# Wider convolution steps, an earlier split of x, and one stacked fp32r product of gates and b_down

## The chip, the cores and the metric

The kernel runs on one core of a Trainium2 chip. The metric is the device time of one execution in microseconds (us), as a median of runs. One core has five engines that run side by side and wait for each other with semaphores: TensorE (PE; its weight loads are listed as PEld), VectorE (DVE), ScalarE (ACT), GpSimd (POOL) and SyncE (SP), which here only issues DMAs.

## What is computed

One layer of an encoder, in float32, for 2048 tokens of width 1024 with 16 meta tokens put ahead of them:

```python
n = rms_norm(h, norm1_g)                       # h = [meta ; x], 2064 rows
proj = n @ w_in                                # 1024 x 1792: q 512, k 128, v 128, u 1024
attn = windowed_attention(rms_norm(q), rms_norm(k), v, attn_sink)
# conv_group(u): GLU, depthwise convolution with 31 taps over the rows, LayerNorm, silu
hc = a * sigmoid(g)                            # a, g: the halves of u, 512 channels each
hc = depthwise_conv(hc, dw_w, 31 taps, padding 15) + dw_b
conv = silu(layer_norm(hc))
h = h + concat(attn, conv) @ w_out
t = rms_norm(h, norm2_g)
# moe: 32 experts, the best 4 of each token
logits = t @ router_w + router_b;  gates = softmax(top 4)
y = act(t[tok] @ w_gate_up + b_gate_up) @ w_down + b_down[expert]
h = h + segment_sum(y * gates, tok)            # the meta rows are dropped at the end
```

The term of `b_down` is taken out of the expert passes: for each token it is the row of gates (32 values, four of them not zero) times the matrix `b_down` (32 x 1024).

## The kernel before

The program is a row of blocks, one behind the other, each with its own code on every engine. All order is written out by hand and kept by semaphores; an engine works off its own list in order.

**project** (lines 193 to 600) handles the 16 meta rows as iteration 0 and then 256 tokens in each of the iterations 1 to 8. PE's list in an iteration is: q, k and v of the first 128 rows (`qkv(0)`), the transposes of the next x rows, a quarter of u (`u(0)`), `qkv(1)`, transposes of q and k, `u(1)`, transposes of x, `u(2)`, transposes, `u(3)`. `qkv(1)` may start only when DVE has taken q and k of `qkv(0)` out of PSUM, which is the end of `norm_heads(0)`. DVE's list has `scale_rows` and `norm_heads` twice each and `glu` four times, and the convolution fills the space between them: `convolve(count)` issues that many of the iteration's steps. A step is one tap of one of four channel groups (`CC` = 4, `TAPS` = 31, so 124 steps), over 256 columns (`PAIR`). Tap 0 is a `tensor_scalar` (line 185), every other tap a `scalar_tensor_tensor` that multiplies, adds and writes back (line 191), which waits for the step of the tap before it. Iteration n convolves the columns of iteration n - 2, so seven iterations, n = 2 to 8, have steps. DVE runs n = 2 to 5 in a loop of two trips of two iterations (`dve.Fori`), and n = 6 to 8 straight.

**attend** (lines 603 to 906) works through 64 units (16 blocks of 128 queries, 4 pairs of heads). In each unit DVE takes the maximum of the scores (`soft`), a reciprocal, in every second unit a product (`store`), and two steps of what is left of the convolution (lines 901 to 911): the last 272 columns, again 124 steps, spread over 62 units. POOL copies the next block's q, k and v from time to time.

**conv_norm** applies LayerNorm and silu to the convolution's result and splits `w_out` into a high and a low fp32r part.

**route** (lines 1097 to 1444) has a pipeline over 16 tiles of 128 tokens. PE's list in a slot i is `project_left(i)`, `ranks(i - 2)`, `turn(i - 1)`, `biases(i - 2)`, `project_right(i)`, `router(i - 1)`. `biases` (line 1338) is the product of gates and `b_down`, two fp32 matmuls with 32 rows. It needs the transposed gates: DVE makes `gate` (line 1408) and increments `picked`, PE waits for `picked` ahead of `ranks` and transposes the gates there (line 1330), ACT copies them out of PSUM (line 1275). PE also waits for the residual sum (DVE, line 1367) before it starts `project_left`, since both use the same PSUM banks.

**plan** turns the counts into a table of passes. **experts** (lines 1570 to 1985) runs the passes. Weights come in pieces of 1 MB into three raw buffers; ACT writes the high part of a piece (`high`), DVE the low part (`low`); two pieces are one chunk, six chunks one pass. The x rows of a pass are gathered by POOL, transposed by PE in six parts (`turn`, line 1840) through two PSUM banks, and split by ACT (`x_high`, line 1783) and DVE (`x_low`, line 1917). A turn waits until DVE has taken the turn two before it. PE's first product of a pass (line 1861) waits for chunk 0 and all six parts of x. In the prologue of the block, ahead of pass 0, both ACT and DVE have the two chunks 0 and 1 (four pieces) and then the six parts of x in their lists.

## Time and profile before

| | us |
|---|---|
| median of 3 runs (3686.64 to 3689.46) | 3687.57 |
| the profiled execution | 3688.14 |
| its span in the profile | 3685.6 |
| PE busy | 3495.2 (95%) |
| DVE busy | 2333.9 (63%) |
| ACT busy | 1543.0 (42%) |
| POOL busy | 807.0 (22%) |

All times below are on the span's own scale, which begins at 0 and ends at 3685.6. project lasts until 509.4, attend until about 772.9, conv_norm until 848.9, route until 1144.7, plan until 1163, and experts from there to the end. A row of the timeline has the start, the length, the engine, the line, the operation, output and inputs, the count (neighbouring instructions merged), and in brackets how long the engine was idle before it and what ended that.

### The profile page before, as it was taken

The page shows a single profiled execution, that of the slowest core. Times are in us where ns is not written, and L with a number is a line of the kernel's source. Part 1 is how long each engine was busy: PE and PEld are TensorE (multiplying, and loading weights), DVE is VectorE, ACT ScalarE, POOL GpSimd, SP SyncE. Part 2 cuts the span into 40 slices and gives each one's busy share as a digit, 9 for nine tenths or more (in the row PEclk, how much of TensorE's full clock was granted, in tenths as well). Part 3 has the DMA queues.
Part 4 walks back from the last instruction along what each step waited for, and adds up shares of the span by engine and source line. Part 5 has one row for each costly group of instructions (what it writes and reads, how often), then busy time and mean ns, then how long its engine had stood idle before and what let it go on. Part 6 is the DMA issues. An engine that isn't in the chain of part 4 may idle for free.

```text
span 3685.6 us, 62478 instructions
## 1 busy us (share of the span) xinstructions
PE 3495.2 (95%) x22114; PEld 3055.6 (83%) x22114; DVE 2333.9 (63%) x3458; ACT 1543.0 (42%) x2160; POOL 807.0 (22%) x772
## 2 busy tenths in 40 slices
PE   7989979977993999999999999999999999999998
PEld 5766756645772999999999999999999999999997
DVE  2799986654554555555555565566567666676675
ACT  2222226663442333334444444444444445445454
POOL 0000012222221222222222222222222222222222
PEclk7999989988995999999999999999999999999999
DMA  3000000012223455555566666566766767777666
GB/s 111 23 19 17 6 24 0 0 49 72 92 100 117 143 150 158 163 162 173 172 184 185 183 190 188 175 208 203 227 202 209 227 217 221 212 228 224 204 216 200
DMA packets 385138, 539.45 MB, mean 146 GB/s; under 512 B 22210, under 2 KB 288451, under 8 KB 384996
## 3 DMA queue, kind: packets, MB, share of 16 engines
q1 hardware_dynamic: 356372, 454.56, 37.4%
q0 software_dynamic: 25712, 82.50, 9.8%
q8 instruction: 75, 1.23, 0.1%
q10 hardware_dynamic: 2944, 0.88, 0.1%
q14 instruction: 35, 0.29, 0.0%
HBM read 478.48 MB, written 59.38 MB: 146 GB/s over the span
## 4 chain that ended last, share of the span: by engine, by line
PE 67%; DMA 0%; DVE 0%; issue 0%; ACT 0%; SPq 0%; ACTq 0%
PE experts_gu_ps L1862 14%; PE experts_gu_ps L1861 14%; PE experts_gu_ps L1863 14%; PE experts_dn_ps L1877 8%; PE experts_dn_ps L1875 8%; PE experts_dn_ps L1876 8%; PE experts_xt_ps L1840 2%; DMA experts_raw<-in_w_gate_up 0%; DVE experts_wl L1909 0%; ACT experts_wh L1777 0%; DVE experts_xl L1917 0%; ACT experts_xh L1783 0%; SPq L1678 0%; SPq L1570 0%; SPq L1574 0%
## 5 line engine op out<-in xcount | busy, mean ns | idle before, releaser
L1861 PE MATMUL experts_gu_ps<-experts_xh,experts_wh 128*128 128x256 f32 (+12 forms) x4096 | 1185.9, 290 | 8.1 <-issue 6.5
L1862 PE MATMUL experts_gu_ps<-experts_xl,experts_wh 128*128 128x256 f32 (+12 forms) x4096 | 1186.4, 290 | 0.2 <-issue 0.2
L1863 PE MATMUL experts_gu_ps<-experts_xh,experts_wl 128*128 128x256 f32 (+12 forms) x4096 | 1185.5, 289 | 0.0
L1909 DVE TENSOR_TENSOR experts_wl<-experts_raw,experts_wh 128x2048 fp32r<-128x2048 f32 x388 | 1011.7, 2614 | 201.3 <-ACT experts_wh L1777 201.3
L1861 PEld LDWEIGHTS experts_gu_ps<-experts_xh,experts_wh 128*128 128x128 f32 x4096 | 779.5, 190 | 10.9 <-issue 9.9
L1862 PEld LDWEIGHTS experts_gu_ps<-experts_xl,experts_wh 128*128 128x128 f32 x4096 | 779.9, 190 | 1.4 <-issue 0.3
L1863 PEld LDWEIGHTS experts_gu_ps<-experts_xh,experts_wl 128*128 128x128 f32 x4096 | 779.6, 190 | 0.3 <-issue 0.3
L1777 ACT ACTIVATE experts_wh<-experts_raw 128x2048 fp32r<-128x2048 f32 x388 | 740.4, 1908 | 18.5 <-DMA experts_raw<-in_w_gate_up 18.0
L1942 DVE TENSOR_SCALAR experts_g_act<-experts_gu_ps,bias_gu 128x256 f32<-128x256 f32 (+1 forms) x256 | 137.9, 539 | 642.4 <-PE experts_gu_ps L1863 642.4
L1875 PE MATMUL experts_dn_ps<-experts_wh,experts_ah 128*128 128x512 f32 x1232 | 491.4, 399 | 0.0
L1877 PE MATMUL experts_dn_ps<-experts_wh,experts_al 128*128 128x512 f32 x1232 | 481.8, 391 | 0.0
L1805 ACT ACTIVATE experts_sg<-experts_g_act 128x256 f32<-128x256 f32 (+1 forms) x256 | 118.2, 462 | 867.4 <-DVE experts_g_act L1942 867.4
L1876 PE MATMUL experts_dn_ps<-experts_wl,experts_ah 128*128 128x512 f32 x1232 | 480.1, 390 | 0.0
L1727 POOL TENSOR_TENSOR experts_sg<-experts_g_act,experts_sg 128x256 f32<-128x256 f32 (+1 forms) x256 | 245.8, 960 | 927.8 <-ACT experts_sg L1805 803.7
L191 DVE SCALAR_TENSOR_TENSOR conv<-hc,taps,conv (+2 forms) x960 | 400.9, 491 | 5.5 <-issue 1.2
L1752 POOL DMA_INDIRECT out<-experts_y_rows,experts_kept x77 | 122.2, 1587 | 818.3 <-ACT experts_y_rows L1822 799.4
L1877 PEld LDWEIGHTS experts_dn_ps<-experts_wh,experts_al 128*128 128x128 f32 x1232 | 231.1, 188 | 50.1
L1876 PEld LDWEIGHTS experts_dn_ps<-experts_wl,experts_ah 128*128 128x128 f32 x1232 | 231.8, 188 | 45.5
L1875 PEld LDWEIGHTS experts_dn_ps<-experts_wh,experts_ah 128*128 128x128 f32 x1232 | 231.5, 188 | 44.4
L1822 ACT ACTIVATE experts_y_rows<-experts_dn_ps,experts_kept 128x512 f32<-128x512 f32 x154 | 106.1, 689 | 384.7 <-PE experts_dn_ps L1877 384.7
L459 PE MATMUL project_u_ps<-project_xT,project_w_in 128*128 128x256 f32 (+1 forms) x1152 | 249.3, 374 | 0.0
L459 PEld LDWEIGHTS project_u_ps<-project_xT,project_w_in 128*128 128x128 f32 x1152 | 215.3, 200 | 25.0
(230 smaller groups left out, 3688.3 us busy)
## 6 DMA issues: line engine op xcount, KB each, us to landing
experts_raw<-in_w_gate_up SPq DMA_DIRECT2D x520, 512.0 KB, 4.4
experts_raw<-in_w_down SPq DMA_DIRECT2D x256, 512.0 KB, 4.7
project_x_rows<-in_x SPq DMA_DIRECT2D x16, 512.0 KB, 3.5
route_x_t<-in_x SPq DMA_DIRECT2D x16, 512.0 KB, 3.9
hn_rows<-route_hn SPq DMA_DIRECT2D x16, 512.0 KB, 2.8
out<-route_h2b SPq DMA_DIRECT2D x16, 512.0 KB, 2.9
project_w_in<-in_w_in SPq DMA_DIRECT2D x8, 896.0 KB, 12.2
conv_norm_w_raw<-in_w_out SPq DMA_DIRECT2D x2, 1024.0 KB, 11.1
```

The source lines that it names most:

```text
L191: return k.nc.vector.scalar_tensor_tensor(out=k.conv[:, c, ds(first, width)], in0=k.hc[:, c, ds(first + (1 + t), width)], scalar=k.taps[:, ...
L459: mm = nc.tensor.matmul(u_ps[:, c, half, 0:cols], w_in[:, kk, first:first + P], xT[par][:, kk, 0:cols], start=kk == 0, stop=kk == KD - 1)
L1727: pool.tensor_tensor(sg[f % 2][:, 0:width], g_act[f % 2][:, 0:width], sg[f % 2][:, 0:width], ALU.mult).then_inc(gs_ready, 1)
L1777: nc.scalar.activation(wh[c % 3][:, part * 4:part * 4 + 4, :], raw[of][:, :, :], ACT.Copy) \
L1861: nc.tensor.matmul(o, h[:, kk, at], xh[:, kk, 0:width], start=kk == 0, stop=False)
L1862: nc.tensor.matmul(o, h[:, kk, at], xl[:, kk, 0:width], start=False, stop=False)
L1863: mm = nc.tensor.matmul(o, lo[:, kk, at], xh[:, kk, 0:width], start=False, stop=kk == KD - 1)
L1875: nc.tensor.matmul(o, ah[:, f, at], h[:, f, :], start=f == 0, stop=False)
L1876: nc.tensor.matmul(o, ah[:, f, at], lo[:, f, :], start=False, stop=False)
L1877: mm = nc.tensor.matmul(o, al[:, f, at], h[:, f, :], start=False, stop=f == F - 1)
L1909: nc.vector.tensor_tensor(wl[c % 3][:, ks, :], raw[(2 * c + part) % 3][:, :, :], wh[c % 3][:, ks, :].bitcast(F32), ALU.subtract) \
L1942: nc.vector.tensor_scalar(g_act[f % 2][:, 0:width], gu_ps[:, f % 2, 0, 0:width], bias_gu[:, f, ds(e, 1)], LIMIT, ALU.add, ALU.min) \
```

## The change

Three edits, which don't touch each other's blocks.

1. The convolution in project runs in steps of 512 columns. A group of 512 columns is worked off over two iterations, 62 steps in each, by n = 3 and 4, 5 and 6, 7 and 8; iteration 2 has none. That leaves 528 columns for attend, whose 124 steps stay 124 and get that width. DVE's loop has n = 3 to 6, and n = 2, 7 and 8 stand outside.
2. In the prologue of experts, ACT and DVE have the six parts of x right behind chunk 0, and chunk 1 after them.
3. In route the gates and `b_down` are each split into a high and a low fp32r part and stacked: 96 rows (gate high, gate low, gate high) against (b high, b high, b low). `biases` stays two matmuls with 512 columns, now fp32r and 96 rows deep. DVE gets three small instructions behind `gate` in each tile, of which the last now increments `picked`; `b_down` is loaded three times instead of once, and split once by ACT and DVE at tile 1.

```diff
-                def iteration(n, par, w):
+                def iteration(n, par, w, group=None):
...
                     steps = [(t, c) for t in range(TAPS) for c in range(CC)]
-                    if isinstance(n, int) and n < 2:
+                    if group is None:
                         steps = []
+                    else:
+                        steps = steps[:len(steps) // 2] if par == 1 else steps[len(steps) // 2:]
...
                         for t, c in steps[:count]:
                             if t == 0:
-                                ins = conv_start(k, c, (n - 2) * PAIR, PAIR)
+                                ins = conv_start(k, c, group * (2 * PAIR), 2 * PAIR)
                             else:
 
-                                dve.wait_ge(conv_step, (n - 2) * (CC * TAPS) + (CC * (t - 1) + c + 1))
-                                ins = conv_add(k, c, t, (n - 2) * PAIR, PAIR)
+                                dve.wait_ge(conv_step, group * (CC * TAPS) + (CC * (t - 1) + c + 1))
+                                ins = conv_add(k, c, t, group * (2 * PAIR), 2 * PAIR)
                             ins.then_inc(conv_step, 1)
...
-                        convolve(4)
+                        convolve(2)
...
-                    if steps:
+                    if steps and par == 1:
 
                         dve.wait_ge(glu_done, CC * n)
-                    convolve(8)
+                    convolve(4)
...
-                    convolve(20)
+                    convolve(10)
...
-                    convolve(12)
...
                         scale_rows(n + 2, 0)
-                    convolve(28)
+                    convolve(14)
...
-                    convolve(8)
+                    convolve(4)
                     glu(0)
                     glu(1)
-                    convolve(20)
+                    convolve(10)
                     glu(2)
-                    convolve(20)
+                    convolve(10)
                     glu(3)
...
-                LOOPED = (LAST - 3) // 2
+                LOOPED = (LAST - 4) // 2
...
+                iteration(2, 0, P)
                 start = chain.n
                 with dve.Fori(0, LOOPED) as pair:
                     for i in range(2):
                         chain.begin((pair * 2 + i) * per + start)
-                        iteration(pair * 2 + (i + 2), i, P)
+                        iteration(pair * 2 + (i + 3), 1 - i, P, pair)
                         assert chain.n == per
                 chain.begin(2 * LOOPED * per + start)
-                for n in range(2 + 2 * LOOPED, ITERS):
-                    iteration(n, n % 2, P)
+                for n in range(3 + 2 * LOOPED, ITERS):
+                    iteration(n, n % 2, P, (n - 3) // 2)
...
-                    t, first, width = b * 2 + (i // 2 + 1), SEQ - 2 * P, 2 * P + META
+                    t, first, width = b * 2 + (i // 2 + 1), SEQ - 4 * P, 4 * P + META
...
-        b_down = sb("b_down", [EXPERTS, D])
+        b_raw = sb("b_raw", [3 * EXPERTS, D])
+        b_parts = sb("b_parts", [3 * EXPERTS, D], F32R)
...
-        gateT = sb("gateT", [EXPERTS, P])
+        gate_parts = two("gate_parts", [P, 3 * EXPERTS], F32R)
+        gateT = sb("gateT", [3 * EXPERTS, P], F32R)
...
-                act.dma_start(b_down[:, :], a["b_down"][0]).then_inc(small_loaded, 16)
+                for n in range(3):
+                    act.dma_start(b_raw[n * EXPERTS:(n + 1) * EXPERTS, :], a["b_down"][0]).then_inc(small_loaded, 16)
 
                 def split_high(t, par, m):
 
+                    if isinstance(t, int) and t == 1:
+                        act.wait_ge(small_loaded, 96)
+                        nc.scalar.activation(b_parts[:, :], b_raw[:, :], ACT.Copy).then_inc(bias_high, 1)
...
-                    nc.scalar.activation(gateT[:, :], lg_ps[0:EXPERTS, P:2 * P], ACT.Copy).then_inc(gateT_ready, 1)
...
-                        pe.wait_ge(small_loaded, 64)
+                        pe.wait_ge(small_loaded, 96)
...
-                    nc.tensor.transpose(lg_ps[0:EXPERTS, P:2 * P], gate[par][:, :], k.ident[:, :]) \
+                    nc.tensor.transpose(lg_ps[0:3 * EXPERTS, P:2 * P], gate_parts[par][:, :].bitcast(F32), k.ident[:, :]) \
                       .then_inc(rank_ready, 1)
 
                 def biases(t, par, m):
                     pe.wait_ge(gateT_ready, t + 1)
+                    if isinstance(t, int) and t == 0:
+                        pe.wait_ge(bias_split, 1)
                     wait(pe, h2b_ready, t)
 
                     for half in range(2):
                         mm = nc.tensor.matmul(gb_ps[:, half * 512:(half + 1) * 512], gateT[:, :],
-                                              b_down[:, half * 512:(half + 1) * 512], start=True, stop=True)
+                                              b_parts[:, half * 512:(half + 1) * 512], start=True, stop=True)
                     mm.then_inc(bias_ready, 1)
...
+                    if isinstance(t, int) and t == 1:
+                        dve.wait_ge(bias_high, 1)
+                        low = slice(2 * EXPERTS, 3 * EXPERTS)
+                        nc.vector.tensor_tensor(b_parts[low, :], b_raw[low, :], b_parts[low, :].bitcast(F32),
+                                                ALU.subtract).then_inc(bias_split, 1)
...
-                        dve.wait_ge(small_loaded, 64)
+                        dve.wait_ge(small_loaded, 96)
...
-                    nc.vector.tensor_reduce(gate[par][:, :], weighted[:, :, :].rearrange("p j e -> p e j"),
-                                            AX_X, ALU.add).then_inc(picked, 1)
+                    choose.after(nc.vector.tensor_reduce(gate[par][:, :], weighted[:, :, :].rearrange("p j e -> p e j"),
+                                                         AX_X, ALU.add))
+                    nc.vector.tensor_copy(gate_parts[par][:, 2 * EXPERTS:], gate[par][:, :])
+                    choose.after(nc.vector.tensor_copy(gate_parts[par][:, 0:EXPERTS], gate[par][:, :]))
+                    nc.vector.tensor_tensor(gate_parts[par][:, EXPERTS:2 * EXPERTS], gate[par][:, :],
+                                            gate_parts[par][:, 0:EXPERTS].bitcast(F32), ALU.subtract).then_inc(picked, 1)
                     assert choose.n == CHOOSE, choose.n
...
                 for c in range(LEAD):
                     for part in range(2):
                         high(0, c, part, PT)
-                for q in range(FULL):
-                    x_high(0, q, PT)
+                    if c == 0:
+                        for q in range(FULL):
+                            x_high(0, q, PT)
...
-                for q in range(FULL):
-                    x_low(0, q, PT)
+                    if c == 0:
+                        for q in range(FULL):
+                            x_low(0, q, PT)
```

What that does to the lists of the engines is shown at three places. The first is DVE's list in project, in the body of the loop, ahead of the first `scale_rows` (lines 499, 500), where the four instructions of tap 0 have been issued: before, and then in the change. `REGISTER_ALU` and `ISA` rows are the waits and their arithmetic.

```order
L518 REGISTER_ALU
L191 ISA
L191 SCALAR_TENSOR_TENSOR conv<-hc,taps,conv 128x256
L498 ISA
L499 RECIPROCAL project_small<-project_small 128x1
L94 ISA
L500 TENSOR_SCALAR project_x_rows<-project_x_rows,project_small 128x1024
```

```order
L185 ISA
L185 TENSOR_SCALAR conv<-hc,taps,tap_bias 128x512
L498 ISA
L499 RECIPROCAL project_small<-project_small 128x1
L94 ISA
L500 TENSOR_SCALAR project_x_rows<-project_x_rows,project_small 128x1024
```

Before, four steps of tap 1 (the last one shown) stood between tap 0 and the reciprocal. Now the reciprocal follows tap 0: each `convolve` issues half as many steps, each twice as wide.

The second is DVE's list in the loop of route, from the end of `weigh_top` to the first instruction of `put_rows`, before and then in the change.

```order
L1403 TENSOR_SCALAR route_powers<-route_powers,route_inverse 128x4
L94 REGISTER_ALU
L1405 TENSOR_TENSOR route_weighted<-route_mask,route_powers 128x128
L94 REGISTER_ALU
L1408 TENSOR_REDUCE route_gate<-route_weighted 128x32
L1415 TENSOR_TENSOR route_rank_all<-route_rk_ps,count 128x32
```

```order
L1423 TENSOR_TENSOR route_weighted<-route_mask,route_powers 128x128
L94 REGISTER_ALU
L1426 TENSOR_REDUCE route_gate<-route_weighted 128x32
L94 REGISTER_ALU
L1428 CAST route_gate_parts<-route_gate 128x32
L1429 CAST route_gate_parts<-route_gate 128x32
L94 REGISTER_ALU
L1430 TENSOR_TENSOR route_gate_parts<-route_gate,route_gate_parts 128x32
L1437 TENSOR_TENSOR route_rank_all<-route_rk_ps,count 128x32
```

PE's wait for `picked` ends with the last of the three new instructions, no longer with the reduction.

The third is ACT's list in the prologue of experts, before and then in the change; DVE's has the same order with its low parts.

```order
L1788 ACT_TABLE_LOAD
L1788 ACTIVATE experts_warm<-eps 128x1
L1777 ACTIVATE experts_wh<-experts_raw 128x2048 x4
L1783 ACTIVATE experts_xh<-experts_xt_ps 128x4x128 x6
L1570 TENSOR_LOAD tab
```

```order
L1810 ACTIVATE experts_warm<-eps 128x1
L1799 ACTIVATE experts_wh<-experts_raw 128x2048 x2
L1805 ACTIVATE experts_xh<-experts_xt_ps 128x4x128 x6
L1799 ACTIVATE experts_wh<-experts_raw 128x2048 x2
L1592 TENSOR_LOAD tab
```

The six parts of x moved ahead of the two pieces of chunk 1.

## Rows read from the trace of the kernel before

**Rows 1.** Stretches: length; PE, PEld, DVE, ACT, POOL busy; PE clock; DMA share; GB/s

```profile
120.00:509.00 389.00, 363.02 (x1509) 273.49 (x1507) 384.81 (x974) 85.36 (x183) 0.00 (x0) 0.98 0.04 14
...
1194.00:3685.00 2491.00, 2473.15 (x16600) 2316.94 (x16599) 1540.55 (x1562) 1110.91 (x1204) 634.72 (x474) 1.00 0.63 193
```

**Rows 2.** Timeline of project, PE (columns as told above)

```profile
119.13 7.03 PE L443 MATMUL project_q_ps<-project_w_in,project_xT 128*128 128x512 f32 x16
...
129.45 1.04 PE L429 MATMUL project_tp<-ident,project_x_rows 128*128 128x128 f32 x8
...
170.25 7.03 PE L443 MATMUL project_q_ps<-project_w_in,project_xT 128*128 128x512 f32 x16
...
249.47 9.95 PE L443 MATMUL project_q_ps<-project_w_in,project_xT 128*128 128x512 f32 x16 [6.88 <-issue]
```

**Rows 3.** Timeline of project, DVE

```profile
120.38 1.38 DVE L185 TENSOR_SCALAR conv<-hc,taps,tap_bias  x4 [0.21 <-DVE hc L548]
...
159.28 8.00 DVE L191 SCALAR_TENSOR_TENSOR conv<-hc,taps,conv  x20
...
235.57 1.67 DVE L191 SCALAR_TENSOR_TENSOR conv<-hc,taps,conv  x4 [1.03 <-issue]
...
509.01 0.42 DVE L548 TENSOR_TENSOR hc<-project_u_ps,project_sig 128x256 f32<-128x256 f32 x1
```

**Rows 4.** Groups by line and shape, DVE: count, busy us, mean ns of one, idle before

```profile
L191 DVE SCALAR_TENSOR_TENSOR conv<-hc,taps,conv 128x256 f32<-128x256 f32 x360 | 144.5, 480 | 0.0
...
L1376 DVE SCALAR_TENSOR_TENSOR route_hn<-route_h,route_rstd,route_g 128x1024 f32<-128x1024 f32 x16 | 20.6, 1285 | 1.1
```

**Rows 5.** Timeline of attend, DVE, some units in its middle

```profile
607.00 0.99 DVE L877 TENSOR_REDUCE attend_top<-attend_s_ps 128x2 f32<-128x800 f32 x1 [1.09 <-PE attend_s_ps L775]
...
610.85 0.99 DVE L877 TENSOR_REDUCE attend_top<-attend_s_ps 128x2 f32<-128x800 f32 x1 [1.14 <-PE attend_s_ps L775]
...
616.20 1.27 DVE L191 SCALAR_TENSOR_TENSOR conv<-hc,taps,conv 128x272 f32<-128x272 f32 x2
```

**Rows 6.** Timeline of attend, DVE in its first unit

```profile
525.03 0.91 DVE L191 SCALAR_TENSOR_TENSOR conv<-hc,taps,conv 128x272 f32<-128x272 f32 x2
```

**Rows 7.** Timeline of route, PE and DVE around one tile's gates

```profile
967.49 0.38 DVE L1408 TENSOR_REDUCE route_gate<-route_weighted 128x32 f32<-128x128 f32 x1
...
967.92 0.41 PE L1326 MATMUL route_rk_ps<-route_chosen,route_before 128*128 128x32 f32 x2
...
968.93 0.19 DVE L1416 TENSOR_TENSOR count<-route_rk_ps,count 128x32 f32<-128x32 f32 x1
...
969.47 1.98 PE L1338 MATMUL route_gb_ps<-route_b_down,route_gateT 32*128 32x512 f32 x4
...
971.38 0.50 PE L1288 MATMUL route_op_ps<-w_high,route_mixed_high 128*128 128x512 f32 x1
...
971.72 0.39 PE L1289 MATMUL route_op_ps<-w_low,route_mixed_high 128*128 128x512 f32 x1
971.95 0.39 PE L1290 MATMUL route_op_ps<-w_high,route_mixed_low 128*128 128x512 f32 x1
```

**Rows 8.** Timeline of route's start, ACT's queue: the one load of b_down

```profile
850.43 0.45 ACTq L1244 DMA_DIRECT2D route_b_down<-in_b_down  x1
```

**Rows 9.** Timeline of route's end: the gates' product of tile 14

```profile
1118.39 3.78 PE L1338 MATMUL route_gb_ps<-route_b_down,route_gateT 32*128 32x512 f32 x4
1118.50 1.02 ACT L1265 ACTIVATE route_hnT<-route_tp_ps 128x1024 f32<-128x1024 f32 x1 [1.44 <-PE route_tp_ps L1307]
```

**Rows 10.** Timeline of the prologue of experts

```profile
1175.61 1.97 PE L1840 MATMUL experts_xt_ps<-ident,experts_xs 128*128 128x128 f32 x8 [41.49 <-DMA experts_xs<-hn_rows,experts_index]
...
1184.38 1.07 ACT L1783 ACTIVATE experts_xh<-experts_xt_ps 128x512 fp32r<-128x512 f32 x2
...
1187.54 1.94 PE L1840 MATMUL experts_xt_ps<-ident,experts_xs 128*128 128x128 f32 x8 [9.96 <-DVE experts_xl L1917]
...
1193.67 0.68 PE L1861 MATMUL experts_gu_ps<-experts_xh,experts_wh 128*128 128x384 f32 x1 [1.59 <-DVE experts_xl L1917]
```

More of the change, by code:

```diff
@@ L549, in glu @@
                                                 ALU.mult).then_inc(glu_done, 1)
[L551 removed]
+                    if steps and par == 1:
                         dve.wait_ge(glu_done, CC * n)
[L554 removed]
+                    convolve(4)
                     if has(n, 1):
                         scale_rows(n + 1, 1)
[L557 removed]
+                    convolve(10)
                     norm_heads(0)
[L559 removed]
+                    convolve(6)
                     if has(n, 2):
                         scale_rows(n + 2, 0)
[L562 removed]
+                    convolve(14)
                     norm_heads(1)
[L564 removed]
+                    convolve(4)
                     glu(0)
                     glu(1)
[L567 removed]
+                    convolve(10)
                     glu(2)
[L569 removed]
+                    convolve(10)
                     glu(3)
@@ L1185, in route @@
         bias_ready = sem("bias_ready")
+        bias_high = sem("bias_high")
+        bias_split = sem("bias_split")
         h2b_ready = sem("h2b_ready")
@@ L1274, in copy_gates @@
                     wait(act, bias_ready, t)
-                    nc.scalar.activation(gateT[:, :], lg_ps[0:EXPERTS, P:2 * P], ACT.Copy).then_inc(gateT_ready, 1)
+                    nc.scalar.activation(gateT[:, :], lg_ps[0:3 * EXPERTS, P:2 * P], ACT.Copy).then_inc(gateT_ready, 1)
                 pipeline(act, TILES, [(3, copy_gates), (2, copy_turned), (0, split_high), (1, square),
@@ L1348, in _ @@
                 norm, choose, put = Chain(dve, chain0), Chain(dve, chain1), Chain(dve, chain2)
-                CHOOSE, PUT = 7, 5
+                CHOOSE, PUT = 9, 5
                 dve.wait_ge(made, 3)
```

## The prediction

> **What bounds the kernel now.** I read the stretches first. From 1194 us on, the expert passes, PE is busy for 2473 of 2491 us at the full clock [rows 1]: that stage is at TensorE's bound, and no part of the change takes work from it. So the change can only let this stage begin earlier, and the question in every earlier block is which engine ends it. In project (120 to 509) DVE is busy for 384.8 of 389 us, PE for 363.0 [rows 1], and the timeline shows the same: DVE has no idle time behind its steps, while PE stands still ahead of a product of q, once for 6.88 us, after which its first products run slower, 16 of them in 9.95 us where 7.03 is the rule [rows 2]. In attend the reverse holds: DVE waits about 1.1 us for each unit's scores [rows 5]. In route PE's list has no gap, but the gates arrive just as PE comes for them: the reduction ends at 967.49 + 0.38 = 967.87 and PE's `ranks` starts at 967.92 [rows 7]. In the prologue of experts PE waits 9.96 us for DVE between its transposes [rows 10].
>
> **The step of 512 columns.** Twenty steps take 8.00 us, 0.40 from one to the next, while one alone lasts 0.48 [rows 3, 4]. The same operation on 1024 columns lasts 1.285 us [rows 4], so a column costs (1.285 - 0.480) / 768 = 1.05 ns, and 256 more of them 0.268. The new step should come every 0.40 + 0.27 = 0.67 us and last 0.75. The ends: 0.53 (columns alone, no fixed part) and 0.75 (no overlap between neighbours). I take 0.67, since the overlap is there in all rows of this line. Two steps of 256 cost 0.80, one of 512 costs 0.67.
>
> **Project.** DVE needs 120.38 to 509.43 us, 389.05 for seven iterations, so 55.6 each [rows 3]. Of that, 124 steps take 49.2 (four of tap 0 in 1.38, 120 at 0.40), the rest is 6.4. Afterwards an iteration has 62 steps, 41.5, plus 6.4, so 47.9 us. PE without waits: its product of q starts at 119.13 in iteration 2 and at 170.25 in iteration 3, 51.12 us later, with no pause in between [rows 2]. So PE becomes the bound. I followed one iteration on both lists, counted from PE's start. DVE finishes the last `glu` of the iteration before at about 1.05, does 4 steps, a `scale_rows` (0.9) and 10 steps, and is at `norm_heads(0)` at 11.3; the squares arrive at about 11.1. Sums, two steps and the products (3.1) end at 14.4. PE comes to `qkv(1)`, which waits for them, at 18.1. Slack 3.7. `norm_heads(1)` has 10 us of slack. The last `glu` ends 1.0 behind PE's last product. DVE's loop pays at its jump back: 1.03 us ahead of the fifth instruction behind it [rows 3]. With up to twice that ahead of the first, an estimate, it is 3.1 us at most, which the 3.7 cover. If that cover is gone, each jump costs its rest once. PE's seven iterations then take 7 x 51.12, less 1.7 in the last, which has none of the two groups of eight transposes (1.04 alone, less where they overlap) [rows 2]: 119.13 + 357.8 - 1.7 = 475.2, and 1.0 for the sigmoid and the last `glu`: 476.2 instead of 509.43. **-33.2 us.**
>
> **Attend.** 120 steps grow by 0.27 us, 32 us of DVE work. A unit takes 610.85 - 607.00 = 3.85 us, of which DVE is idle for about 1.1 [rows 5]; two wider steps take 0.54 of that. Where POOL copies at the same time, two steps last 1.27 instead of 0.91 [rows 5, 6]; the copies go on for some 0.5 us more than the steps, so I add up to 0.3 there, in one unit of four. Still below the idle time, and PE sets the end. The beginning has no such cover: DVE goes without a pause through the four steps of tap 0, two more steps (0.91) and the next maximum, and PE's scores of unit 3 wait for the exponentials that follow from it [rows 6]. There tap 0 costs 4 x 0.13 more and the two steps 0.54. **+1.1 us**, between 0 and 4.
>
> **Route.** The gates' product takes PE from 969.47 to 971.38, 1.91 us for four fp32 records, and the first product behind it 0.34 to the next, where fp32r products otherwise come every 0.23 [rows 7]. Two fp32r products of the same 512 columns: 0.34 + 0.23 = 0.57, and the 0.34 behind them becomes 0.23. Saved 1.45 per tile; the ends are 0 (no faster than fp32) and 1.5. Against it stand three small DVE instructions behind the reduction: the second overlaps the first, the third waits for both. One on 32 columns lasts 0.19 [rows 7], so I take 0.1 + 0.2 + 0.19 = 0.49 us, with ends of 0.3 and 1.1. Since only 0.05 us lie between the reduction's end and the start of `ranks` [rows 7], all of it is PE's wait. The other chain through that place (residual, squares, two table loads, exponentials) stays as it is, and so does ACT's copy of the gates, covered by the transposes ahead of `biases`. Net 0.96 per tile, 14 tiles: -13.4. At the end the clock is at half: tile 14's product lasts 3.78, and `router(15)` behind it could start when ACT's copy of hnT is done, at 1118.50 + 1.02 = 1119.52 [rows 9], 2.6 us before the product ends. With 0.49 lost twice, -1.6. At the start ACT's queue issues two more loads of 0.45 each ahead of its first split [rows 8]: +1.0. The split of `b_down` itself (about 1 us on ACT and 1 on DVE, at tile 1) lies under PE's first tile, which lasts 13 us, as does the landing of the loads. **-14.0 us.**
>
> **Prologue of experts.** The first two turns end at 1177.6 [rows 10]. ACT has finished chunk 0 by then, but turns to chunk 1 and starts on x only at 1184.38; the third turn starts at 1187.54 and the first product at 1193.67, 6.1 us after it [rows 10]. With x first, the first part is split (0.6 + 0.7) by 1178.1, the third turn starts at 1178.2, and the product 6.1 later, at 1184.3. Chunk 1 then follows: ACT's two pieces until about 1187.2, DVE's until 1190. PE needs it at the end of chunk 0, 96 products or some 18 us after its start, at 1202. The two weight loads that wait for chunk 1's low parts are issued 3 to 4 us later than before, and are wanted at 1202 and 1210. **-9.4 us**, between -8 and -10.5.
>
> **Sum.** -33.2 + 1.1 - 14.0 - 9.4 = -55.5. The profiled execution took 3688.14 us, 2.5 more than its span and 0.6 more than the median of the runs; it becomes 3632.6, the median 3687.57 - 55.5 = 3632.1, rounded to 3632. Conv_norm, plan and the passes keep their lengths.
>
> **A rule against it.** The rows show starts 0.40 apart at a length of 0.48 [rows 3, 4]. The Trainium skill, "VectorE: DVE Perf Modes", section "The DRAIN you can't avoid", says that the next instruction does not start until the pipe has emptied. By that a step would cost its whole length. This case's trace differs at 256 columns; at 512 no row shows it.
>
> **The rivals.**
> (a) The new step costs its whole length, 0.75. Then a DVE iteration is 62 x 0.75 + 6.4 = 52.9 us, more than PE's 51.1, and DVE stays the bound by 1.8 in six iterations and loses the last iteration's 1.7: 12 us are lost, 3644. The rows speak against it. 7%.
> (b) PE still waits at `qkv(1)`, by 1 to 2 us in each of six iterations, as it did for 2 to 7 before, because DVE comes late to `norm_heads(0)`. Costs 6 to 12, 3638 to 3644. Against it: 3.7 us of slack. 10%.
> (c) Route gains nothing: the split of the gates costs as much as the product saves (1.1 and 1.45, or fp32r at 96 rows is slow). 3641 to 3646. 7%.
> (d) Attend turns to DVE: where the wider steps meet POOL's copies they are held longer than the 1.1 us, and the chain to PE loses it. 60 units by 0.2: +12, 3644. 6%.
> (e) Slower than before: the 512-column step costs 0.87 us or more, by a stall between neighbours that grows with the width. Six iterations at 0.87 take 6 x (62 x 0.87 + 6.4) = 362 us, with the 51 of iteration 2 project is 24 us longer than before, and that eats the 22 of the other parts; from there on it is slower, at 0.89 it is 3697. All rows of the operation, the 1.285 at 1024 columns above all, speak against it. 2%.
> (f) The change does not do what it says: the product is not on PE's path, or x is not what the first product waits for. Both are: PE has no gap in route, and the trace names DVE's x part as what ended the wait [rows 10]. Included in (c).
>
> **How the numbers follow.** Forecast 68%, at 3632 with 3625 to 3638 as its own range (a few slots of route have more slack than the one shown, which can give 2 us; the handovers can take some). 80% needs (b) and half of the others: 3622 to 3645. A measurement of this kernel can tell 0.2%, 7 us, from no change. Faster by more than that: all but (e) and mishaps, 0.97; within it 0.01; slower 0.02.
>
> **What would show it.** In the profile of the changed kernel: steps of 512 columns every 0.66 to 0.67 us; DVE idle ahead of each `glu` and PE without a wait ahead of q, with project's end at about 476; attend as long as before plus 1; a wait of PE of some 0.5 us ahead of `ranks`, and gb products of 0.57 together; first expert product 9 us sooner after the prologue's begin. Wrong would be: PE waits at q, a step above 0.72, or a unit of attend longer than 3.85.

## The result, and the profile after it

Before 3687.36 us (median of 4 runs, 3686.64 to 3689.46), after **3620.14 us** (median of 4, 3617.39 to 3621.84): a ratio of 0.9816, with an interval from 0.98 to 0.9832. That is 67.2 us less, where 55.5 were forecast. The profiled execution went from 3688.14 to 3617.39, its span from 3685.6 to 3615.8.

I cut both spans at the same seven places, by the start of the first product of each stage.

| stage, us | before | after | difference | forecast |
| --- | --- | --- | --- | --- |
| start to iteration 2 of project | 119.13 | 114.38 | -4.75 | 0 |
| iteration 2 to attend's first product | 400.36 | 367.15 | -33.21 | -33.2 |
| attend | 253.96 | 255.01 | +1.05 | +1.1 |
| conv_norm and route's first split | 79.66 | 79.86 | +0.20 | +1.0 |
| route's first product to the prologue | 322.50 | 306.02 | -16.48 | -15.0 |
| prologue | 18.06 | 8.74 | -9.32 | -9.4 |
| passes | 2491.93 | 2484.64 | -7.29 | 0 |

(The forecast's -14.0 for route held +1.0 at its start.) Project, attend and the prologue came out as foreseen. What is missing from the forecast is 4.75 before iteration 2, 7.3 in the passes, in neither of which the change touches anything, 1.5 in route, and 0.8 ahead of route's first product.

**Project.** The stretches of project's body and of the passes in the changed kernel:

```profile
114.00:471.00 357.00, 356.60 (x1513) 272.42 (x1511) 290.46 (x478) 85.76 (x184) 0.00 (x0) 1.00 0.05 15
1131.00:3615.00 2484.00, 2471.60 (x16600) 2316.49 (x16600) 1544.75 (x1564) 1114.00 (x1206) 636.14 (x474) 1.00 0.64 195
```

Against [rows 1] PE and DVE have changed places: PE busy for 356.6 of 357 us, DVE for 290. PE's timeline:

```profile
165.50 7.03 PE L443 MATMUL project_q_ps<-project_w_in,project_xT 128*128 128x512 f32 x16
...
216.61 7.03 PE L443 MATMUL project_q_ps<-project_w_in,project_xT 128*128 128x512 f32 x16
```

The products of q start 51.12 apart, without a pause, and so in all seven iterations (the last at 421.07). DVE's timeline shows the idle time that was to come:

```profile
304.67 6.71 DVE L191 SCALAR_TENSOR_TENSOR conv<-hc,taps,conv  x10
312.11 0.42 DVE L550 TENSOR_TENSOR hc<-project_u_ps,project_sig 128x256 f32 x1 [0.74 <-ACT project_sig L386]
...
471.05 0.42 DVE L550 TENSOR_TENSOR hc<-project_u_ps,project_sig 128x256 f32<-128x256 f32 x1 [0.36 <-ACT project_sig L386]
```

Ten steps in 6.71 us are 0.66 to 0.67 from one to the next. Their length is in the groups by line and shape:

```profile
L191 DVE SCALAR_TENSOR_TENSOR conv<-hc,taps,conv 128x528 f32<-128x528 f32 x120 | 94.7, 830 | 4.6 <-issue 0.2
L191 DVE SCALAR_TENSOR_TENSOR conv<-hc,taps,conv 128x512 f32<-128x512 f32 x120 | 80.6, 745 | 0.0
```

Length 0.745, start to start 0.67: both terms as worked out. Rival (a), 3644, falls. The Trainium skill, "VectorE: DVE Perf Modes", section "The DRAIN you can't avoid", says that an operation starts only when the pipe has emptied, and in the same paragraph that one which is not held starts earlier. The rows at 512 columns, like those at 256, agree with the second sentence, which the forecast left out: 0.67 from start to start at a length of 0.745.

**Attend.** The start-up pays. PE's scores of unit 3, before and after:

```profile
528.38 0.94 PE L771 MATMUL attend_s_ps<-attend_k_band,attend_q_block 64*128 64x400 f32 x4 [0.66 <-ACT attend_probs L831]
```

```profile
491.47 0.94 PE L774 MATMUL attend_s_ps<-attend_k_band,attend_q_block 64*128 64x400 f32 x4 [1.24 <-ACT attend_probs L834]
```

They start 8.89 us after attend's first product before and 9.94 after, and that is the whole 1.05. DVE's chain sets it: from its first maximum (522.59 and 484.63) to these scores 5.79 us pass before and 6.84 after. PE's wait grows by only 0.58 of that, since PE also works more slowly ahead of it in the second execution (its scores of unit 2 take 1.24 us instead of 0.94). In the middle DVE's idle time shrinks but remains:

```profile
554.70 0.99 DVE L880 TENSOR_REDUCE attend_top<-attend_s_ps 128x2 f32<-128x800 f32 x1 [0.58 <-PE attend_s_ps L778]
...
558.55 0.99 DVE L880 TENSOR_REDUCE attend_top<-attend_s_ps 128x2 f32<-128x800 f32 x1 [0.60 <-PE attend_s_ps L778]
```

A unit lasts 3.85 as in [rows 5], and DVE idles for 0.58 where it was 1.1: the two steps took 0.5 of it.

**Route.** One slot in the changed kernel, DVE first, then PE (compare [rows 7]):

```profile
926.31 0.38 DVE L1426 TENSOR_REDUCE route_gate<-route_weighted 128x32 f32<-128x128 f32 x1
926.73 0.18 DVE L1428 CAST route_gate_parts<-route_gate 128x32 fp32r<-128x32 f32 x1
926.82 0.17 DVE L1429 CAST route_gate_parts<-route_gate 128x32 fp32r<-128x32 f32 x1
927.03 0.19 DVE L1430 TENSOR_TENSOR route_gate_parts<-route_gate,route_gate_parts 128x32 fp32r<-128x32 f32 x1
```

```profile
927.27 0.41 PE L1337 MATMUL route_rk_ps<-route_chosen,route_before 128*128 128x32 f32 x2 [0.39 <-DVE route_gate_parts L1430]
...
927.87 1.04 PE L1318 MATMUL route_tp_ps<-ident,route_hn 128*128 128x128 f32 x8
928.66 0.72 PE L1351 MATMUL route_gb_ps<-route_b_parts,route_gateT 96*128 96x512 f32 x2
929.22 0.39 PE L1299 MATMUL route_op_ps<-w_high,route_mixed_high 128*128 128x512 f32 x1
```

The product takes 928.66 to 929.22, 0.56 us. A slot is 15.33 us where it was 16.41, 1.08 less and not 0.96. From the start of `ranks` to that of the product 1.39 us pass, 1.55 before: behind the transposes the fp32r product starts 0.16 sooner than the fp32 one did (why is not shown), and the forecast had counted only what follows the product. The wait costs 0.54, not 0.49.

**Prologue.** The rows that answer to [rows 10]:

```profile
1122.42 1.97 PE L1863 MATMUL experts_xt_ps<-ident,experts_xs 128*128 128x128 f32 x8 [43.08 <-DMA experts_xs<-hn_rows,experts_index]
...
1125.04 1.94 PE L1863 MATMUL experts_xt_ps<-ident,experts_xs 128*128 128x128 f32 x8 [0.65 <-DVE experts_xl L1940]
...
1131.16 0.69 PE L1884 MATMUL experts_gu_ps<-experts_xh,experts_wh 128*128 128x384 f32 x1 [1.59 <-DVE experts_xl L1940]
```

The wait of 9.96 ahead of the third turn is now 0.65, and from that turn to the first product 6.12 us pass, 6.13 before.

**The passes.** What PE waited for in them, by the view of waits, first before (from 1200), then after (from 1160):

```profile
PE experts_gu_ps L1861 <- issue: 6.5, 5, 2.2
PE experts_gu_ps L1862 <- issue: 0.2, 1, 0.2
```

```profile
PE experts_gu_ps L1884 <- issue: 1.3, 1, 1.3
```

The timeline of before has four of these stops, each at the first gate/up product of a pass:

```profile
2045.12 0.39 PE L1861 MATMUL experts_gu_ps<-experts_xh,experts_wh 128*128 128x288 f32 x1 [1.35 <-issue]
...
3002.70 0.36 PE L1861 MATMUL experts_gu_ps<-experts_xh,experts_wh 128*128 128x224 f32 x1 [1.36 <-issue]
...
3203.91 0.36 PE L1861 MATMUL experts_gu_ps<-experts_xh,experts_wh 128*128 128x208 f32 x1 [1.37 <-issue]
...
3472.37 0.35 PE L1861 MATMUL experts_gu_ps<-experts_xh,experts_wh 128*128 128x192 f32 x1 [2.15 <-issue]
```

After has one:

```profile
1622.91 0.41 PE L1884 MATMUL experts_gu_ps<-experts_xh,experts_wh 128*128 128x320 f32 x1 [1.35 <-issue]
```

Counted from the prologue these are passes 10, 23, 26 and 30 of 32 before, and pass 6 after. Each of them is the first pass of a new width (288 columns after 304, and so on), and PE's program has a loop of its own per width. So a stop lies where PE goes on to a loop that it has not run yet, though not at each of the 12 changes of width. (Idle times inside a pass, up to 1.0 us, are not counted as stops here.) Behind the longest stop the clock falls for a moment (0.58 in 3474 to 3478):

```profile
3474.00:3478.00 4.00, 4.00 (x24) 4.00 (x22) 1.13 (x1) 0.00 (x0) 0.00 (x0) 0.58 1.06 256
```

and that pass lasts 68.3 us where its neighbours last 66.5.

### The profile page after: what moved, and what is told of

Same layout as the page of the kernel before. It is cut to its first block, busy times and chain, and to the rows that moved or that the text cites. A ratio compares the mean times of both kernels' runs of the same rounds, so it can differ in the third digit from the quotient of the medians.

```text
span 3615.8 us, 61501 instructions
## 1 busy us (share of the span) xinstructions
PE 3456.6 (96%) x22082; PEld 3045.9 (84%) x22082; DVE 2279.0 (63%) x3011; ACT 1544.4 (43%) x2161; POOL 828.0 (23%) x772
## 4 chain that ended last, share of the span: by engine, by line
PE 68%; DMA 0%; DVE 0%; issue 0%; ACTq 0%; ACT 0%; POOLq 0%
PE experts_gu_ps L1885 14%; PE experts_gu_ps L1886 14%; PE experts_gu_ps L1884 14%; PE experts_dn_ps L1900 8%; PE experts_dn_ps L1898 8%; PE experts_dn_ps L1899 8%; PE experts_xt_ps L1863 2%; DMA experts_xs<-hn_rows,experts_index 0%; DMA experts_index<-slot_list 0%; DVE experts_wl L1932 0%; ACTq L1687 0%; DVE experts_xl L1940 0%; ACT experts_xh L1805 0%; POOLq L1600 0%; POOLq L1730 0%
## 5 line engine op out<-in xcount | busy, mean ns | idle before, releaser
L191 DVE SCALAR_TENSOR_TENSOR conv<-hc,taps,conv (+2 forms) x480 | 337.1, 766 | 4.6 <-issue 0.2
```

The costliest lines, as they stand in the source:

```text
L191: return k.nc.vector.scalar_tensor_tensor(out=k.conv[:, c, ds(first, width)], in0=k.hc[:, c, ds(first + (1 + t), width)], scalar=k.taps[:, ...
```

## The experiments

**Theory after the comparison:** the parts the change touches are worth 58 us; the start of project differs by chance; the stops in the passes depend on something that the change moved. **Rivals:** the convolution's new form shortens the start; the other prologue, which moved loads, took the stops away; the stops are chance.

### One part at a time, and before again

Each of the first three is the kernel before with one part of the diff (its hunks in project and attend; in route; in the prologue). The fourth is unchanged.

> The kernel before with the convolution steps of 512 columns alone (project, and 528 in attend). Stages of the changed kernel give project from its iteration 2 on 33.2 us shorter and attend 1.05 longer: 32.2 less. Theory: the 4.75 us that project's first two iterations were shorter, and 7.3 of the passes, are chance between executions, so the median falls by 32, to about 3655, within 3, and the product of q in iteration 2 starts anywhere between 114 and 120. Rival: the convolution's new form itself shortens the start of project (its start is at 114.4 again) and the time falls by 37 to 44.

Measured 3656.49 (3651.96 to 3661.83), ratio 0.9914 (0.9898 to 0.9931).

> The kernel before with the gates' product alone changed. By the stages of the changed kernel: 0.2 later at route's start, 1.08 less in each of 14 slots, 1.4 less at the end: 16.3 us less, the median at about 3671. By the forecast's own term: 14.0 less, 3673.5. Rival: the start of project is earlier by 4.75 here too, though nothing in it is changed, then the start depends on the program as a whole or on chance, not on the steps.

Measured 3667.12 (3659.59 to 3668.99), ratio 0.9949 (0.9932 to 0.9965): 4 less than its own stage gives.

> The kernel before with x ahead of chunk 1 in the prologue of experts alone. From the end of plan to the first product 9.3 us less. Theory: the median falls by 9.3, to 3678. Rival: the passes' stalls at their jumps back (6.7 us of PE idle before, 1.35 in the changed kernel) went because of this part, which moved the loads that run beside them; then the time falls by 14 to 17, to 3671 to 3674, and PE's idle time in the passes is below 2 us.

Measured 3673.32 (3669.99 to 3684.77), ratio 0.9971 (0.9955 to 0.9987). More than 9.3, though 9.3 is inside the interval.

> The kernel before, unchanged, profiled a second time. Theory: the start of iteration 2 (119.13 us the first time) and PE's idle time inside the passes (6.7 us the first time) vary between executions by several us, and come out otherwise here. Rival: they belong to the program, and 119.1 and 6.7 come again within 0.3 us.

Measured 3685.57 (3682.8 to 3688.84), ratio 0.9997. By stages:

| us | iteration 2 starts | project | attend | route | prologue | passes | stops at passes |
| --- | --- | --- | --- | --- | --- | --- | --- |
| steps only | 117.45 | 367.15 | 255.22 | 323.53 | 17.59 | 2498.25 | 10, 23, 26, 30 |
| route only | 111.84 | 400.16 | 253.95 | 305.01 | 17.66 | 2488.89 | 6 |
| prologue only | 112.02 | 400.00 | 254.51 | 323.08 | 8.74 | 2492.45 | 10, 23, 26, 30 |
| before again | 117.74 | 400.01 | 253.97 | 323.88 | 17.94 | 2490.69 | 10, 23, 26, 30 |

Three things follow. Each part gives its own stage what it gave in the whole change. The start of project lies anywhere between 112 and 119 in programs whose start is the same. And the stops are not chance: they stand at the same four passes in all profiles without route's part, and go to pass 6 with that part alone, which is over before the first pass begins. The rivals on the convolution and the prologue fall.

The start is TensorE's clock. It falls to half while PE goes on without a pause, and comes back 7 to 8 us later in one execution than in the other. Windows of before, then of "prologue only" (the clock is the third number from the end):

```profile
36.00:40.00 4.00, 4.00 (x20) 2.98 (x20) 0.63 (x3) 1.44 (x3) 0.00 (x0) 0.59 0.31 119
48.00:52.00 4.00, 4.00 (x21) 4.00 (x21) 0.17 (x1) 0.76 (x3) 0.00 (x0) 0.50 0.00 0
64.00:68.00 4.00, 4.00 (x10) 2.45 (x11) 0.17 (x1) 2.66 (x5) 0.00 (x0) 0.50 0.02 6
```

```profile
36.00:40.00 4.00, 4.00 (x25) 2.43 (x26) 0.92 (x2) 1.44 (x3) 0.00 (x0) 1.00 0.17 68
48.00:52.00 4.00, 4.00 (x20) 3.92 (x20) 0.00 (x0) 0.17 (x1) 0.00 (x0) 0.50 0.13 52
64.00:68.00 4.00, 4.00 (x12) 1.82 (x11) 0.00 (x0) 0.00 (x0) 0.00 (x0) 1.00 0.00 0
```

All 18 profiles bear this out. PE is busy for 35.00 of the 35 us from 36 to 71 in each. Where the mean granted clock of that stretch is 0.76, iteration 2 starts at 111.8 to 112.1; at 0.71, 114.4 to 115.0; at 0.66, 115.6; at 0.61, 117.4 to 117.7; at 0.56, 118.7 to 119.1. What makes the clock differ from one execution to the next is not shown.

### The changed kernel again, without route, and with its code moved

> The changed kernel, unchanged, profiled again and timed in more rounds. Theory: its stages from iteration 2 of project to the first expert product come again within 0.5 us (project 367.15, attend 255.01, conv_norm 79.86, route 306.0, prologue 8.74); iteration 2 starts anywhere between 111 and 120 (114.38 before); and the passes again show one stop of PE of 1.35 us, at the jump to the sixth pass, with 2484 to 2486 us in all. Rival: the stops in the passes are chance too, and stand at other passes or are several.

Measured 3619.93 (3617.34 to 3622.45), ratio 0.9813 (0.98 to 0.9826); start 114.97, project 367.15, attend 255.02, route 306.57, prologue 8.75, passes 2486.15 with one stop of 1.94, at pass 6.

> The changed kernel with route's part undone, so that PE's program is again as long as in the kernel before. Theory of the place of the code: PE's stops in the passes come back at the jumps to passes 10, 23, 26 and 30, the passes take 2491 us again, and the time is 16.5 (route) and 5 to 6 (passes) above the changed kernel: 3641 to 3643. Rival, that the stops went with the shorter steps or the other prologue: the passes stay at 2485 and the time is 3636.5.

Measured 3647.96 (3643.85 to 3658.1), ratio 0.9895 (0.9876 to 0.9914). Stops at 10, 23, 26 and 30, as foreseen; the time is 5 above the range expected. The passes took 2496.36, 5 more than foreseen, and this is where:

```profile
PE experts_gu_ps L1865 <- DVE experts_wl L1913: 3.0, 1, 3.0
```

A chunk of weights is late in pass 14, where a pass goes from three tiles to two: that pass lasts 76.1 us here and 70.1 in the kernel before. It is there in 4 of 18 profiles, with no relation to the change that I can see.

The padded kernel adds nothing but waits on a semaphore that is already full:

```
                 for q in range(FULL):
                     turn(0, q, PT)
...
+                pe.wait_ge(banks_cleared, 2)
+                for n in range(23):
+                    pe.wait_ge(banks_cleared, 2)
```

(ahead of the first turn; the one wait behind it goes.)

> The changed kernel with 23 waits on an already full semaphore added to PE's program ahead of the passes, in the 42 us in which PE waits for the first rows: about as many instructions as the fp32r product has fewer (12 products in the program at four instructions instead of two, less the one added wait). Theory of the place of the code: the stops go back to passes 10, 23, 26 and 30 and the passes take 2490 to 2492, the time rises by 5 to 6, to 3625 or 3626, with nothing else changed. Rival: stops depend on route's work or timing, not on where the code lies: one stop at pass 6, 3620.

Measured 3627.71 (3622.59 to 3636.23), 7.8 above the changed kernel beside it, ratio 0.9839 (0.9821 to 0.9857); passes 2493.86. Its stops:

```profile
1982.41 0.39 PE L1887 MATMUL experts_gu_ps<-experts_xh,experts_wh 128*128 128x288 f32 x1 [2.18 <-issue]
...
2940.65 0.36 PE L1887 MATMUL experts_gu_ps<-experts_xh,experts_wh 128*128 128x224 f32 x1 [1.88 <-issue]
...
3142.12 0.36 PE L1887 MATMUL experts_gu_ps<-experts_xh,experts_wh 128*128 128x208 f32 x1 [1.65 <-issue]
...
3410.27 0.35 PE L1887 MATMUL experts_gu_ps<-experts_xh,experts_wh 128*128 128x192 f32 x1 [1.86 <-issue]
```

The same four widths as before. No work, transfer or order was changed, only where PE's code of the passes lies in its program. So the place of the code sets the stops: route's fp32r product needs fewer instructions than the fp32 one, and all the code behind it moved.

> The changed kernel with PE's order in a slot of route changed: the eight transposes of the next tile ahead of the rank products, so that the gates' three small operations lie under them, and six products of the right half ahead of the gates' product, so that ACT's copy lies under those. Theory: in the changed kernel PE waits 0.39 us in each slot ahead of the rank products, 0.54 from start to start more than before; that goes, 14 x 0.5 = 7 us, to about 3613, the slot becomes 14.8 instead of 15.33. Rival: PE waits for DVE's norm_rows at the transposes instead, or DVE's own chain becomes the bound: slot 15.2 or more, 3618 to 3622.

PE's list at the end of the slot becomes: transposes of the next tile, `ranks`, six products of the right half, gates' product, the rest.

```
-                pipeline(pe, TILES, [(0, project_left), (2, ranks), (1, turn), (2, biases), (0, project_right),
-                                     (1, router)])
+                pipeline(pe, TILES, [(0, project_left), (1, turn), (2, ranks), (0, right_first), (2, biases),
+                                     (0, right_rest), (1, router)])
```

Measured **3611.62** (3608.8 to 3618.41), ratio 0.9788 (0.9773 to 0.9803). Its PE has no gap there:

```profile
931.77 1.03 PE L1321 MATMUL route_tp_ps<-ident,route_hn 128*128 128x128 f32 x8
932.64 0.31 PE L1340 MATMUL route_rk_ps<-route_chosen,route_before 128*128 128x32 f32 x2
...
934.52 0.64 PE L1354 MATMUL route_gb_ps<-route_b_parts,route_gateT 96*128 96x512 f32 x2
```

The product comes every 14.75 us (934.52, 949.27), 0.58 less than a slot of the changed kernel, and route is 296.4 instead of 306.6. It beats both kernels.

### The slack in project, and the split alone

The filler, ahead of `norm_heads(0)`, twice or four times:

```
+                    for _ in range(2 if w != META else 0):
+                        chain.after(nc.vector.tensor_reduce(
+                            filler[:, :], w_in[:, 0, 0:D].rearrange("p (h d) -> p h d", d=P), AX_X, ALU.add))
```

> The changed kernel with two filler reductions over 1024 columns on DVE ahead of norm_heads(0) in each iteration of project, some 1.2 us each by the 0.82 for 640 columns, 2.5 in all (their result is not used). Theory: PE is the bound at 51.12 us per iteration and there are 3.7 us of slack at norm_heads(0), so the filler costs nothing: from iteration 2 to attend's first product 367.15 again, within 0.3. Rival, that the slack is smaller than forecast: PE waits ahead of q in each iteration, 1 to 2 us in each of six, 373 to 379.

Measured 3619.56 (2 runs), project 368.39, 1.2 longer, where at most 0.3 was expected. The fillers last 2.46. PE waits once in seven iterations, elsewhere not:

```profile
PE project_q_ps L444 <- issue: 1.0, 1, 1.0
```

> The same with four filler reductions, 5.1 us in all. Theory: DVE's iteration becomes 47.9 + 5.1 = 53.0 us, above PE's 51.12, and 5.1 is above the slack of 3.7: PE waits ahead of q again, starts of q 53.0 apart, project 367.15 + 6 x 1.9 = 378 to 379. Rival, that DVE has far more room than forecast: no wait, 367.15 again.

Measured 3633.6 (2 runs), project 380.88, 13.7 longer. PE waits six times, for 0.8 to 1.4 us in five and 3.52 in one, where the products of q behind it also run slower (16 in 9.88 us, 7.03 elsewhere):

```profile
PE project_q_ps L444 <- issue: 9.3, 6, 3.5
```

Four fillers of 1.23 are 4.9 us; less the forecast's slack of 3.7 that is 1.2, and such is the usual wait. The one odd wait stands in both kernels in the iteration at whose begin DVE's loop jumps back. There 2.46 of filler and the jump together exceed 3.7 by 1.0, so the jump costs about 2.2; with four it is 3.52 - 1.2 = 2.3. The forecast had 3.1 at most for it, covered by the 3.7: that is right, with 1.5 to spare. My expectation of 53.0 per iteration was too high, the usual one is 52.1 to 52.8.

> The kernel before with the three small operations on the gates added on DVE and nothing else (their result is not used; PE's product stays fp32 with 32 rows). It sizes the loss alone. By the starts in the changed kernel: a slot of route grows by 0.54 us, 16.41 to 16.95, route by 14 x 0.54 and some at the end, 8 to 9 us; by the forecast's 0.49: 6.9 and 1. PE's program is not longer, so its stops stay at passes 10, 23, 26 and 30, and the median is 3695 to 3697. Rival: the loss is hidden in part, since the 0.05 us between DVE and PE is not the whole of the slack, and the slot grows by less than 0.4.

Measured 3699.94 (3694.45 to 3708.46), ratio 1.004 (1.0025 to 1.0054). The slot is 16.94, 0.53 more than before, route 331.64 against 322.5 to 324.1 in five programs with the old route. The split costs what the whole change showed; the stops stay at 10, 23, 26 and 30. The time is 3 us above what was expected; the profile's passes had the late chunk of pass 14 (3.4), but whether the timed runs did is not known.

### Where PE's code lies

> The kernel with the transposes first (3611.6) and 12 waits on a full semaphore added to PE's program ahead of the passes, half of the number that brought the four stops back. Theory: the place of PE's code alone sets at which class of passes it stops; another place gives another set, between none (2483 us for the passes, 3609 to 3611) and four (2490 and more, 3617). Rival: the set depends on the route part only, and stays at pass 6 alone, 3611.6.

Measured 3624.36 (3622.39 to 3625.97), ratio 0.9829 (0.9813 to 0.9846): five stops, at 6, 10, 23, 26 and 30, one more than the most that was foreseen,

```profile
PE experts_gu_ps L1890 <- issue: 8.8, 5, 2.4
```

and the 12 waits cost 12.7 us, of which the passes of the two profiles show 11.1.

What is fetched around such a place, the queues of the 5 us ahead of the stop at 3001 in the kernel before:

```profile
q8 instruction: 1, 0.02, 1.4%
```

Ahead of a jump back within a width (2930 to 2940) there is no such packet. Over the trace these packets are 16.4 KB each (75 with 1.23 MB), 17 of them in the first four passes, which hold 2208 products and as many weight loads: some 260 instructions to a packet. The Trainium skill, "Runtime: NRT & Kernel Launch", section "Instruction fetch mechanics", says that an engine's instructions stream in blocks of 16 KiB or 256 instructions, and that a taken branch out of what is loaded stalls until its block has come. The size of the packets agrees with that. The stops agree with it in part only. In each of the 18 profiles one such packet begins near each of the twelve changes of width, from 2.0 us ahead of the end of PE's last product to 0.5 us behind it, and none at a jump back; yet PE stops at none to five of the twelve. Ahead of pass 11 of the kernel before, where PE does not stop, the packet begins 1.5 us before that end; ahead of pass 10, where it stops for 1.35 us, 1.4 us before it. So the packet shows that new code is fetched at these places, and not why PE waits at some of them. Four more runs asked what the place is measured against.

> The kernel with the transposes first and 64 waits on a full semaphore in PE's program ahead of the passes (12 gave stops at passes 6, 10, 23, 26 and 30; none gave 6 alone). Theory of a grid of some 260 instructions: this is a quarter of a packet on and gives a third set; the passes take between 2483 (no stop) and 2497 (five). Rival, total length or chance: no relation between the set and the padding.

> The same with 128 waits, half a packet on. Theory: another set than with 0 or 12, passes 2483 to 2497. If a place is free of stops, the time is 3609 to 3611.

> The same with 192 waits, three quarters of a packet on. Theory: another set again, passes 2483 to 2497.

> The same with 256 waits, about one whole packet on. Theory of the grid: the set of no waits comes back, one stop at pass 6 and passes of 2484 to 2486, the time 3611 to 3613. Rival: the set is unlike that of no waits (two stops or more, 3614 to 3625), then the grid is another or the total length counts.

| waits added | stops at passes | passes, us | median | ratio (interval) |
| --- | --- | --- | --- | --- |
| 0 | 6 | 2485.64 | 3611.62 | 0.9788 (0.9773 to 0.9803) |
| 12 | 6, 10, 23, 26, 30 | 2496.78 | 3624.36 | 0.9829 (0.9813 to 0.9846) |
| 64 | 14, 20, 23 | 2487.78 | 3617.24 | 0.9812 (0.9796 to 0.9828) |
| 128 | none | 2482.72 | 3610.69 | 0.9793 (0.9777 to 0.981) |
| 192 | 2 | 2487.76 | 3610.7 | 0.9798 (0.9781 to 0.9814) |
| 256 | 8 | 2487.98 | 3618.31 | 0.9815 (0.9799 to 0.9832) |

The set changes with every length, and 128 waits are free of stops (each of these four has one profile). The 256 waits also cost time of their own, which the padding was not meant to do: they outlast PE's wait for the first rows. The rows have landed at 1113.63, and PE's first turn starts at 1116.91, with no releaser:

```profile
1116.91 1.30 PE L1866 MATMUL experts_xt_ps<-ident,experts_xs 128*128 128x128 f32 x5 [48.12 <-issue]
```

About 3.3 of its 3618.31 us are that and not the passes. And 256 did not bring the set of 0 back: the theory of a grid of one packet falls, or one packet is not 256 of these waits. What the place is measured against stays open. Of the versions, the transposes first is the gain (8.3 us on the changed kernel beside it); 128 waits on top are no faster within the measurement.

## Why the prediction was right or wrong

**Right:** project (-33.21 for -33.2), by its own steps: the step at 0.67, PE the bound at 51.12, and the slack of 3.7, which the fillers measured. Attend (+1.05 for +1.1), paid in the start-up. The prologue (-9.32 for -9.4). Rivals (a), (b), (d) and (e) fall with these, and (c) with route. One sum in the working is off by 0.2 without effect: 1.38 + 120 x 0.40 is 49.4, not 49.2.

**Mis-sized:** route, "-14.0 us". The term per tile was 0.96 and measured 1.08: the product's start behind the transposes (0.16) was left out, the split cost 0.05 more than forecast. At route's start +1.0 was too much: the stage ahead of route's first product is 80.0 in the mean of six profiles without its part and 80.5 in six with it. In profiles the stage from the first product to the prologue is 323.4 without the part (five, 322.5 to 324.1) and 306.0 with it (six, 305.0 to 306.7): 17.4 less where 15.0 was forecast; the term per tile is 14 x 0.12 = 1.7 of that.

**The step that failed:** "Conv_norm, plan and the passes keep their lengths." The passes did not. Without the late chunk of pass 14, those with the old place of the code took 2490.7 to 2493.9 (four profiles), those with one stop at pass 6 2483.8 to 2486.2 (five profiles): about 7 us. The forecast read PE's 2473 of 2491 busy us as a bound that no part of the change touches, and did not ask what the idle rest was. In fact the change took instructions out of PE's program ahead of the passes, and that moved the stops: 6.2 us in four of them before, 1.35 in one after, and behind the longest a pass longer by 1.8 at a lower clock. The view of waits held 6.7 us of PE's idle time there, under "issue", which names no releaser.

**Not the change:** the 4.75 us ahead of iteration 2. In 18 profiles it starts between 111.8 and 119.1, with a mean of 115.3 in the five without and 115.4 in the thirteen with the new steps; the profile of before was at the late end, and its clock says why. The medians need none of it: 33.2 - 1.05 - 0.5 + 17.4 + 9.3 + 7 = 65, against the 67.2 measured, and the interval of the ratio is 6 us either way.

The range ended at 3622 because every rival in it was a loss. No case was for a gain in a stage that the change does not touch.

## What to carry to other kernels

Idle time of the bound engine that has no releaser belongs in the account, with its place: if it stands where the engine enters new code, any edit ahead of it in that engine's program can add or take 1 to 3 us per place, 14 in all here (passes of 2482.72 and 2496.78). Before crediting such a difference to an edit, pad the engine's program with satisfied waits and look whether it moves; but see that the waits themselves end in time. And where an added wait falls on PE, look for work already in its list that can go ahead: eight transposes covered the whole of it.

## What the hardware did unexpectedly

- PE stops for 1.1 to 2.8 us on entering a loop that it has not run yet, at some widths and not at others. Which ones follows from where the code lies: the same four in seven profiles of six programs, pass 6 alone in six profiles of five. A packet of instructions is fetched at every such entry, stop or not. Behind some stops the clock falls for a few us as well (0.58 in 3474 to 3478).
- TensorE's granted clock is at half from 45 to 50 us on in all 18 profiles, while PE works without a pause, and returns between 62 and 71 us. In some of them it is at half for some us before that too. It moves the whole program by up to 7 us from one execution to the next.
- Behind the same eight fp32 transposes the fp32r product started 0.16 us sooner than the fp32 one (1.39 and 1.55 us after the start of `ranks`).
- A chunk of weights comes 3.0 to 3.6 us late at one place of pass 14 in 4 of 18 executions; its cause was not looked into.
